# A scan loop that shares TensorE with dense matmuls: 24 and 17 of them in alternate pairs of tiles

## What was changed

The number of dense matmuls in a pair is 24 for an even pair and 17 for an odd one, and a table BEFORE counts those in front of each pair. The output products of a group move from the odd pair into the even pair before it, behind 19 of the 24. KEYS, the count at which the keys of GLA are taken up, is 8 lower, as eight matmuls fewer stand in the loop. ScalarE's evacuations follow the new counts.

```diff
-EARLY, PAIR, LATE, SIX = 16, 21, 6, 6
-KEYS = EARLY + 16 * PAIR + 44
+EARLY, EVEN, ODD, LATE, FIRSTS = 16, 24, 17, 6, 19
+BEFORE = [EARLY + EVEN * ((p + 1) // 2) + ODD * (p // 2) for p in range(17)]
+KEYS = BEFORE[16] + 44
...
         for p in range(ST // 2):
-            drain(halves(EARLY + PAIR * p + 9))
+            drain(halves(BEFORE[p] + 9))
             g = (p + 1) // 2
             if p % 2 and g < ST // STAB:
                 s5_table_act(g, link)
-                drain(halves(EARLY + PAIR * p + 16))
+                drain(halves(BEFORE[p] + 16))
                 if g + 1 < ST // STAB:
                     s5_turns_act(g + 1)
             if p == ST // 2 - 2:
                 gate_act(link)
-            drain(halves(EARLY + PAIR * (p + 1)))
-        drain(halves(EARLY + PAIR * (ST // 2) + LATE))
+            drain(halves(BEFORE[p + 1]))
+        drain(halves(BEFORE[ST // 2] + LATE))
...
         for p in range(ST // 2):
             s5_bu(p)
-            fill(SIX)
-            if p >= 3 and p % 2:
-                s5_y((p - 3) // 2)
-            fill(PAIR - SIX)
+            if p >= 2 and p % 2 == 0:
+                fill(FIRSTS)
+                s5_y(p // 2 - 1)
+            fill(BEFORE[p + 1] - filled[0])
         fill(LATE)
         s5_y(ST // 4 - 1)
         fill(KEYS - filled[0])
```

## The program it belongs to

```python
proj = xn @ w_in[l]                        # u, q, k, v, r, z_gla, z_ssm: the dense matmuls
...
bu_re = jnp.einsum('bcgh,gnh->bcgn', uf, bb_re)      # input products
bu_im = jnp.einsum('bcgh,gnh->bcgn', uf, bb_im)
... # x_t = Lbar x_{t-1} + Bbar u_t, a complex scan over the tokens
y = jnp.einsum('bcgn,ghn->bcgh', s_re, cr) - jnp.einsum('bcgn,ghn->bcgh', s_im, ci)   # output products
...
g_s = jax.nn.gelu(y_s)                               # y_s = y + d_skip * u
glu = g_s @ w_glu[l] + b_glu[l]
```

## Baseline

| what | value |
|---|---|
| median of three runs | 1574.13 us (1572.68 to 1576.23) |
| profiled execution, and its span | 1573.54 us, 1571.8 us |
| busy share of the span | PE 81%, DVE 61%, POOL 32%, ACT 22% |
| scan loop, first input products to last output products | 51.1 to 254.5 us |
| granted clock, 50 to 290 us in stretches of 10 us | 1.00, but 0.83 (110 to 120), 0.73 (130), 0.93 (140), 0.83 (160), 0.96 (180), 0.87 (190) |
| one group of output products (32 instructions) | 2.04 us at 88.72 us |
| wait of TensorE before the last output products | 0.69 us at 252.57 us, until POOL L660 |

### Profiler output for the unedited kernel

How to read it: one execution, slowest core, us unless ns; L and a number is a source line. 1 busy time by engine, 2 the same in 40 slices (tenths; PEclk the granted TensorE clock), 3 DMA queues, 4 the chain that set the end, 5 groups by cost and what they waited for, 6 DMA issues and landing times.

```text
span 1571.8 us, 14675 instructions
## 1 busy us (share of the span) xinstructions
PE 1280.6 (81%) x5254; PEld 914.9 (58%) x5254; DVE 958.2 (61%) x1852; ACT 344.5 (22%) x703; POOL 505.1 (32%) x400
## 2 busy tenths in 40 slices
PE   6989899999999999999999998556665555566554
PEld 4766677888888888886788886222222222222221
DVE  6888886142301000323522369998898998989877
ACT  2533252221200000122402222111111211111111
POOL 2466673000000000000000225665555555555550
PEclk9999999999999999999999999887788787877886
DMA  6222233344344444332253299999999999999994
GB/s 255 82 107 80 81 129 113 108 138 160 135 160 155 142 158 161 134 108 82 92 183 116 101 422 421 422 422 421 421 422 421 422 421 422 422 421 422 422 421 203
DMA packets 55166, 390.15 MB, mean 248 GB/s; under 512 B 6208, under 2 KB 6528, under 8 KB 8384
## 3 DMA queue, kind: packets, MB, share of 16 engines
q0 software_dynamic: 37680, 272.38, 41.8%
q1 hardware_dynamic: 16416, 114.44, 20.2%
q10 hardware_dynamic: 1008, 2.52, 0.4%
HBM read 388.27 MB, written 1.05 MB: 248 GB/s over the span
## 4 chain that ended last, share of the span: by engine, by line
PE 54%; DMA 21%; DVE 15%; POOL 5%; issue 2%; ACT 2%; ACTq 0%; DVEq 0%; POOLq 0%
DMA ring<-in_expert,arena 16%; PE psD L965 14%; PE psD L1011 7%; PE psD L398 7%; PE psD L915 5%; DMA arena<-in_expert,arena 5%; PE psD L984 4%; POOL arena L1995 2%; PE psB L1842 2%; PE psD L1333 2%; DVE ring L2008 1%; POOL feat L1995 1%; PE psD L589 1%; PE psD L904 1%; DVE arena L2008 1%
## 5 line engine op out<-in xcount | busy, mean ns | idle before, releaser
L965 PE MATMUL psD<-feat,ring 128*128 128x256 f32 (+1 forms) x1120 | 246.1, 380 | 3.8 <-DVE feat L352 3.2
L965 PEld LDWEIGHTS psD<-feat,ring 128*128 128x128 f32 x1120 | 211.9, 190 | 34.2 <-issue 4.5
L1995 POOL DMA_INDIRECT feat<-in_expert,arena x77 | 114.1, 1482 | 190.7 <-DVE arena L1970 159.7
L1995 POOL DMA_INDIRECT arena<-in_expert,arena x102 | 123.1, 1207 | 120.3 <-DVE arena L1970 73.0
L2207 POOL DMA_DIRECT2D feat<-in_pq x1 | 0.6, 582 | 460.9 <-PE psN L328 460.9
L2008 DVE CUSTOM_DVE_ANT_0 arena<-arena,feat 128x1024 f32<-128x1024 f32 x102 | 121.8, 1221 | 40.6 <-DMA arena<-in_expert,arena 40.6
L915 PE MATMUL psD<-feat,ring 128*128 128x256 f32 (+1 forms) x576 | 136.0, 394 | 0.3 <-ACT feat L951 0.3
L1842 PE MATMUL psB<-arena 128*128 128x512 f32 x128 | 82.9, 807 | 58.5 <-ACT arena L1902 58.5
L915 PEld LDWEIGHTS psD<-feat,ring 128*128 128x128 f32 x576 | 110.2, 194 | 26.4 <-issue 9.2
L398 PE MATMUL psD<-feat,ring 128*128 128x256 f32 x512 | 110.8, 379 | 0.0
L1011 PE MATMUL psD<-feat,ring 128*128 128x256 f32 x512 | 110.7, 379 | 0.0
(11 more groups left out here) (540 smaller groups left out, 2173.4 us busy)
## 6 DMA issues: line engine op xcount, KB each, us to landing
ring<-in_w SPq DMA_DIRECT2D x107, 1024.0 KB, 4.8
arena<-in_expert,arena POOLq DMA_INDIRECT x102, 23.6
feat<-in_expert,arena POOLq DMA_INDIRECT x77, 20.0
feat<-in_xT SPq DMA_DIRECT2D x2, 544.0 KB, 4.5
arena<-in_w_akv POOLq DMA_DIRECT2D x1, 1024.0 KB, 5.3
feat<-in_memT POOLq DMA_DIRECT2D x1, 1024.0 KB, 8.7
feat<-in_pq POOLq DMA_DIRECT2D x1, 1024.0 KB, 5.1
out<-feat SPq DMA_DIRECT2D x4, 256.0 KB, 4.9
```

Of the source, the lines that this page charges most:

```text
L965: mm = nc.tensor.matmul(psD[:, 2 * (c % 2) + m, 0:T], ring[:, c % RING, k, m * P:(m + 1) * P], x[:, k], start=(k == 0), stop=(k == KT - 1))
L1995: (nc.gpsimd.indirect_dma_start(GPAIR[b], None, a["expert"], bass.IndirectOffsetOnAxis(ap=EID[:, t, c:c + 1], axis=0)) .then_inc(s_gb[b], 16))
```

## Expected

TensorE, nearly saturated from the scan loop to the expert stage, was taken as the bound. Of 25 us lost there, 6 given back at the loop's end and 1 for jitter leave 18: 1556 us, between 1550 and 1566.

## Timing with the edit

Faster: a run takes 0.76% less time than it did.

| | before | after |
|---|---|---|
| median of 16 runs each | 1574.04 us | 1560.82 us |
| ratio, with its 95% interval | 1 | 0.9924 (0.9913 to 0.9936) |
| span of the profiled execution | 1571.8 us | 1559.4 us |
| scan loop, first input products to last output products | 51.1 to 254.5 us | 51.3 to 238.7 us |
| first matmul of w_o_gla | 347.9 us | 335.5 us |

The kernel became 13.2 us faster; 18 were forecast. From w_o_gla on both traces do the same things, each 12.4 us earlier after the change, up to the end. So all of it was won before that point, in and just behind the loop.

What follows compares the result with a forecast made beforehand.

Steps and rivals of the forecast that it cites:

- 13.8 and 8.7: Scan loop after the change: TensorE's us per even and odd pair, both just above VectorE's 13.7 and 8.4.
- Balance: Scan loop: TensorE's work per pair follows VectorE's uneven 13.7 and 8.4 us, so six alternating waits nearly vanish.
- the early output products find their inputs: Even pair: inputs end some 7 us into the pair, while the 19 matmuls ahead take 8.4 us.
- The waits inside the loop: Scan loop: TensorE waits 16.6 us for VectorE before the change; the six waits should nearly vanish after it.
- 1 us of jitter: Allowance of 1 us taken off the expected gain.
- The sum: TensorE's work per pair: dense matmuls at 0.444 us each, input products 1.1 us, output products 2.0 us.
- The end of the loop gives back 6 us: Shorter last pair: last output products wait 3 us for VectorE's chain, plus another 3 us of low clock.
- The 25 us to be won: Scan loop before: TensorE time lost on the path, 16.6 us of waits and about 8.5 us of low clock.
- The slower way: Odd pairs: ScalarE's 8.4 us in an 8.7 us pair stalls TensorE by 4 us each, 1582 us; slower 0.03.

## Looking back

### Why the prediction was right in its direction and 5 us too large

**The main cause.** The output products of a group (2.0 us of TensorE) moved from the odd pair, where VectorE has 8.4 us of work, into the even one, where it has 13.7. That move alone, with 21 dense matmuls in every pair as before, took 1559.8 us against 1573.0: as much as the whole change gains (ratio 0.9914; the whole change has 0.9924). The new counts 24 and 17 alone took 1567.5 us. On top of the move they show no gain in the kernel as changed, because eight matmuls leave the loop with them and its end then waits; with these eight put back ahead of the last output products the kernel took 1556.0 us, 3.8 less than the move alone. Before, an even pair in the middle of the loop lasted 12.1 us, which is VectorE's chain from one set of input products to the next, and TensorE stood waiting at its end; the odd pair lasted 12.5 to 14.6 us, which is TensorE's own work there and the low clock behind the wait. Now the pairs last 13.85 and 8.65 us once v is projected; 13.8 and 8.7 were forecast.

**Balance was the right mechanism, and not the whole of it.** The forecast held that each engine waits for the other in turn and that equal pairs end it. With the output products just as early but 15 and 26 matmuls, so that TensorE's work was as uneven as before, at most 3 us of the gain were left (1572.3 us against 1574.3, or 1571.5 without two executions that took some 13 us more) and TensorE waited 17.8 us again. But with the work balanced and the output products late (28 and 13), the five shorter of ten executions took 1568.2 to 1569.3 us, under half of the gain, and VectorE lost 10.4 us waiting for output products. 6.2 of these fell into six pairs which took 6.5 us longer than in the changed kernel, and in which VectorE waited for no input products. The forecast had only checked that the early output products find their inputs; that VectorE stops waiting for them is a part of the gain that it did not name.

**The waits inside the loop were to vanish, but for 1 us of jitter: this is the term that was mis-sized.** 4.8 us of idle TensorE and 1.7 us of low clock (a clock of 0.83 over 10 us) stayed, all between 100 and 160 us. The sum priced every dense matmul at 0.444 us. While v is projected, 8 of a chunk's 24 matmuls fill only 32 columns of the array, and 16 of their instructions take 1.07 us instead of 3.5. There 24 and 17 matmuls are too little work, and VectorE, 98% busy from 100 to 200 us, sets the pace. With v moved behind r in the order, there was no such wait between 60 and 150 us, and all of them lay between 150 and 205 us. The Trainium skill (TensorEngine Tiling (Array Packing), Performance Considerations) gives a stationary operand of 32 columns four tiles side by side; the trace agrees, as far as 3.3 times the pace (3.5 / 1.07).

**The end of the loop gives back 6 us: about right.** The forecast let the last output products be reached 11.3 us after the input products of their pair, and VectorE's chain need 14.5. The trace shows 14.6 us (220.73 to 235.31), 3.3 of them a wait of TensorE, and 1.7 us of low clock around it. With the eight matmuls that had left the loop put ahead of these products the kernel took 1556.0 us, 4.8 less (3.8 when each is compared with the runs of the kernel before timed with it).

**The 25 us to be won were 23.6.** TensorE's gaps between 50 and 260 us were 15.1 us in the windows of the profile before; the forecast had taken 16.6 from the waits of the weight loads, which begin before the matmul ahead of them has ended. The low clock was 8.5 us as stated. 23.6 less 6.5 inside the loop less 5.0 at its end is 12.1 us, and the spans differ by 12.4.

**The slower way did not happen.** ScalarE's table and turns (8.4 us in the forecast; 7.7 in the trace before, 196.85 to 204.58 us) in an 8.65 us pair stalled no dense matmul inside the loop: the trace of the changed kernel has no wait of these matmuls for ScalarE there.

### What to carry to other kernels

Where two engines hand over once per stage, compare their work stage by stage and not in sum: here both had about the same in two pairs together, and still lost 24 us, as one was long where the other was short. Moving 2 us from the long stage to the short one was enough, while either half of what the move does brought 2 to 6 of the 13 us (early but unbalanced, balanced but late). Price the filler by its own rows in each stage, since a form of matmul that is three times as fast opens the gap again, and look at the end of the loop, where the last hand-over has nothing behind it: what is won inside can be lost there, as 4 of the 17 us that could be had were here.

### What the runs showed of the hardware that was not expected

How long TensorE waits does not say by itself whether its clock falls: behind a wait of 1.60 us (changed kernel, 130.79 us) the stretch had 0.83, behind one of 2.04 us (the place of the output products alone, 109.17 us) the two stretches around it had 1.00.

The lower level can also hold for long in a stage with the same instructions. In the attention stage, 450 us behind the loop, all kernels have a stretch at the lower level, 1.2 GHz, in the profiled execution. In six of the eight it is short (a clock of 0.50 to 0.72 over the lowest 6 us). These are the windows of the changed kernel (first fence), and those of the kernel with 28 and 13 matmuls and late output products (second), at the same place of the program:

```profile
705.00:711.00 6.00, 6.00 (x13) 3.23 (x11) 1.86 (x7) 3.82 (x13) 0.00 (x0) 0.57 0.04 16
711.00:717.00 6.00, 5.19 (x24) 3.14 (x23) 1.98 (x4) 0.38 (x1) 0.00 (x0) 0.86 0.00 0
717.00:741.00 24.00, 23.53 (x121) 18.45 (x121) 14.04 (x30) 5.02 (x18) 0.00 (x0) 1.00 0.25 88
```

```profile
716.00:722.00 6.00, 6.00 (x18) 3.50 (x18) 1.50 (x6) 3.29 (x12) 0.00 (x0) 0.58 0.00 1
722.00:746.00 24.00, 23.20 (x58) 13.54 (x58) 4.37 (x8) 0.77 (x2) 0.00 (x0) 0.50 0.12 44
746.00:752.00 6.00, 6.00 (x35) 5.34 (x32) 5.03 (x6) 0.38 (x1) 0.00 (x0) 0.86 0.00 0
```

In one the clock is back after some 10 us, in the other it stays at 0.50 for 24 us more, with TensorE busy by the profile for 23.2 of them, and the projections of this stage take 79.3 us (712.2 to 791.5) instead of 68.6. That is 10.7 of the 13 us between the middles of the two groups of executions. The kernel with the eight matmuls put back shows the same in the one of its five executions that took 1567.2 us: a clock of 0.50 from 702 to 729 us, TensorE busy for 26.2 of these 27 us, and the same projections in 79.3 us. The Trainium skill (TensorE: Matmul & The Clock Gate, What's actually happening) says that the half rate is the default and that activity lifts it; the first fence agrees, and the second does not, as 23.2 us of busy time at 0.50 lifted nothing. What decides between the two was not tried.
